# Stick value pages weighed in four 32-column TensorE tiles; masks and forget gates as rows of the low query pass

### Which function is being tuned?

```python
def stick_breaking(q, k, v, qpos, kpos, kvalid):
    z = jnp.einsum('bqhd,bkhd->bhqk', q, k).astype(jnp.float32) / math.sqrt(HEAD_DIM)
    mask = (kpos[None, :] < qpos[:, None]) & kvalid[None, :]
    log_keep = jnp.where(mask, jax.nn.log_sigmoid(-z), 0.0)
    after = lax.cumsum(log_keep, axis=3, reverse=True) - log_keep
    a = jnp.where(mask, jnp.exp(jax.nn.log_sigmoid(z) + after), 0.0)
    return jnp.einsum('bhqk,bkhd->bqhd', a.astype(v.dtype), v)

def forgetting_attn(q, k, v, cq, ck, qpos, kpos, kvalid):
    s = jnp.einsum('bqhd,bkhd->bhqk', q, k).astype(jnp.float32) / math.sqrt(HEAD_DIM)
    s = s + (jnp.swapaxes(cq, 1, 2)[:, :, :, None] - jnp.swapaxes(ck, 1, 2)[:, :, None, :])
    mask = (kpos[None, :] <= qpos[:, None]) & kvalid[None, :]
    p = jax.nn.softmax(jnp.where(mask, s, NEG), axis=-1)
    return jnp.einsum('bhqk,bkhd->bqhd', p.astype(v.dtype), v)
...
    o_sb = stick_breaking(q_sb, k_all[:, :, :H_SB], v_all[:, :, :H_SB], qpos, kpos, kvalid)
    o_fx = forgetting_attn(q_fx, k_all[:, :, H_SB:], v_all[:, :, H_SB:], c[:, past:], c, qpos, kpos, kvalid)
    xs = xs + merge(o_sb, o_fx, g_sb, g_fx, w_out)
    xs = xs + mlp(xs, norm_mlp, w_up, w_down)
```

### Which lines change?

The eight value pages of the stick half are weighed by TensorE in a new job, `("dec_pages", 0)`, in head 9: eight matmuls with 32-column stationary tiles, four to a round, as the forget half had them already, followed by VectorE's selection of each head's row. `weigh_pages` on GpSimd goes. In the scores, the high queries are still held twice against the high and the low keys (three matmuls, one a row). The low queries are now held once, in partitions 0 to 63 of `ql`, one copy for each row of keys, with a second tile of keys, `kx`, whose partitions 0 to 63 hold the high keys of this head again, copied by ScalarE (`keys_again`). Partitions 64 to 127 of `ql` and `kx` hold the masks (as sums of steps over the keys, each switched on for the queries that it concerns) and in forget heads the high and low gate sums, of which VectorE selects the head's pair by a maximum and a minimum with two columns of `sel`. The bfloat16 mask matmul and the gate matmul go: 6 matmuls a head instead of 9 (stick) and 12 (forget). `keys_again(n)` and `queries_low(n)` wait until `scores(n - 1)` has read the buffers.

```diff
+def masked_queries(row):
+
+    t0, t1 = row * ROW, (row + 1) * ROW
+    first, last = SEQ - CORES, SEQ - 1
+    hidden = [q for q in range(OWN) if first - CORES * q >= t1]
+    edge = [q for q in range(OWN) if q not in hidden and last - CORES * q >= t0]
+    return hidden, edge
+
+
+def mask_rows(own_col):
+
+    table = np.zeros((P, N_MASKS), np.float32)
+    table[:, 0:3], table[:, 3:6], table[:, 6:9] = -1.0, 2.0 * T, -1.0
+    for row in range(3):
+        hidden, edge = masked_queries(row)
+        for r, q in zip(MASK_ROWS, edge):
+            table[r, [row, 3 + row, 6 + row]] = own_col[q], q, q
+        if hidden:
+            table[FULL_ROW, [row, 3 + row, 6 + row]] = 2.0 * T, hidden[0], hidden[-1]
+        else:
+            table[FULL_ROW, [3 + row, 6 + row]] = edge[-1] + 1, OWN - 1
+    return table
+
+
+def low_queries(n):
+
+    return n + 1 + max(0, n + 1 - H_FOX)
...
-    9: value_jobs(3, 0, 1) + norm_jobs(5) + value_jobs(3, 1, 5) + [("dec_out", 0)],
+    9: value_jobs(3, 0, 1) + norm_jobs(5) + value_jobs(3, 1, 4) + [("dec_pages", 0)] + value_jobs(3, 4, 5) + [("dec_out", 0)],
...
-def weigh_pages(eng, b, s):
-
-    weights = b["dec_s"][:, 0]
-    first = cache_slot(b, 0)
-    for i, page in enumerate(range(PAGES)):
-        slot, count = unit_arrived(("v", 0, page))
-        x = cache_slot(b, slot)
-        eng.wait_ge(s["cache_in"][slot], count)
-        x3 = x.rearrange("p (h d) -> p h d", d=HD)
-        eng.tensor_tensor(x3, x3, weights[:, page, :].unsqueeze(2).broadcast_to([P, H_FOX, HD]), ALU.mult
-                          ).then_inc(s["weighed"], 1)
-        eng.wait_ge(s["weighed"], i + 1)
-        if i:
-            if i > 1:
-                eng.wait_ge(s["page_sum"], i - 1)
-            eng.tensor_tensor(first, first, x, ALU.add).then_inc(s["page_sum"], 1)
...
-        v=m.buf("v", 2, NBLK, GW), k=m.buf("k", T), ks=m.buf("ks", 2, TZ, dtype=F32R), qs=m.buf("qs", 2, 2, OWN, dtype=F32R), norm=m.buf("norm", NBLK * P), rstd=m.buf("rstd", T),
-        mask_sb=m.buf("mask_sb", TZ, dtype=BF16), mask_fox=m.buf("mask_fox", TZ, dtype=BF16),
-        decay=m.buf("decay", TZ, dtype=F32R), sel=m.buf("sel", H_FOX, dtype=F32R),
+        v=m.buf("v", 2, NBLK, GW), k=m.buf("k", T), ks=m.buf("ks", 2, TZ, dtype=F32R), qs=m.buf("qs", 2, OWN, dtype=F32R), ql=m.buf("ql", 3, OWN, dtype=F32R), norm=m.buf("norm", NBLK * P), rstd=m.buf("rstd", T),
+        kx=m.buf("kx", 2, TZ, dtype=F32R), sel=m.buf("sel", 2, H_FOX),
...
-            if n == 8:
-                pool.wait_ge(s["dec_w"], 1)
-                weigh_pages(pool, b, s)
...
-            act.activation(b["qs"][at, h, 0, :], b["q"][at, p, 0:OWN], ACT.Copy).then_inc(s["qs_hi"], 1)
-            act.activation(b["qs"][other, h, 0, :], b["q"][at, p, 0:OWN], ACT.Copy).then_inc(s["qs_hi"], 1)
+            act.activation(b["qs"][at, h, :], b["q"][at, p, 0:OWN], ACT.Copy).then_inc(s["qs_hi"], 1)
+            act.activation(b["qs"][other, h, :], b["q"][at, p, 0:OWN], ACT.Copy).then_inc(s["qs_hi"], 1)
             if h == 0:
                 keys_ready(p)
             act.activation(b["ks"][at, h, 0:TP], b["k"][at, 0:TP], ACT.Copy).then_inc(s["ks_hi"], 1)
+
+        def keys_again(n):
+
+            h = n % 2
+            if n:
+                act.wait_ge(s["z"], n)
+            act.wait_ge(s["ks_hi"], n + 1)
+            act.activation(b["kx"][0:HD, n // H_FOX, 0:TP], f(b["ks"][h * HD:(h + 1) * HD, h, 0:TP]), ACT.Copy).then_inc(s["kx"], 1)
...
-            first = 0 if fox or not h else 5 if n == 7 else 2
+            first = 0 if fox or not h else {1: 3, 7: 5}.get(n, 2)
...
                 act.activation(b["a"][:, :], b["a"][:, :], ACT.Ln, bias=one[:, :]).then_inc(s["l_done"], 1)
+                if not h:
+                    keys_again(n + 1)
+                if n == 0:
+                    act.wait_ge(s["masks"], N_MASKS)
+                    act.activation(b["kx"][HD:HD + H_FOX, 1, 0:TP], f(b["kx"][0:H_FOX, 1, 0:TP]), ACT.Copy
+                                   ).then_inc(s["decay_hi"], 1)
...
             else:
+                if not h:
+                    keys_again(n + 1)
                 exponent(n)
...
             if new_keys:
+                keys_again(n + 1)
                 keys_high(p + 1, 1)
...
-            dve.wait_ge(s["qs_hi"], 4 * p + 2 * h + 2)
-            for out in (at, other):
-                dve.tensor_tensor(b["qs"][out, h, 1, :], b["q"][at, p, 0:OWN], f(b["qs"][at, h, 0, :]), ALU.subtract
-                                  ).then_inc(s["qs_lo"], 1)
             dve.wait_ge(s["ks_hi"], 2 * p + h + 1)
             dve.tensor_tensor(b["ks"][other, h, 0:TP], b["k"][at, 0:TP], f(b["ks"][at, h, 0:TP]), ALU.subtract).then_inc(s["ks_lo"], 1)
+
+        def queries_low(n):
+
+            p, h = n // 2, n % 2
+            at = slice(h * HD, (h + 1) * HD)
+            three_times = lambda x: x.unsqueeze(1).broadcast_to([HD, 3, OWN])
+            if n:
+                dve.wait_ge(s["z"], n)
+            dve.wait_ge(s["qs_hi"], 2 * n + 2)
+            dve.tensor_tensor(b["ql"][0:HD, :, :], three_times(b["q"][at, p, 0:OWN]), three_times(f(b["qs"][at, h, :])),
+                              ALU.subtract).then_inc(s["q_lo"], 1)
+            if n >= H_FOX:
+                g = n - H_FOX
+                dve.wait_ge(s["masks"], N_MASKS)
+                dve.wait_ge(s["q_lo"], low_queries(n - 1))
+                dve.tensor_scalar(b["ql"][HD:, :, :], f(b["ql"][HD:, :, :]), b["sel"][HD:, 0, g:g + 1], b["sel"][HD:, 1, g:g + 1],
+                                  ALU.max, ALU.min).then_inc(s["q_lo"], 1)
+
+        def mask(which, compare):
+
+            for row in range(3):
+                t0, t1 = row * ROW, min(TP, (row + 1) * ROW)
+                dve.tensor_scalar(b["kx"][HD:, which, t0:t1], ramp[HD:, t0:t1], b["own_col"][HD:, row:row + 1], NEG, compare, ALU.mult
+                                  ).then_inc(s["masks"], 1)
+
+        def query_rows():
+
+            for row in range(3):
+                dve.tensor_scalar(b["ql"][HD:, row, :], ramp[HD:, 0:OWN], b["own_col"][HD:, 3 + row:4 + row], None, ALU.is_ge
+                                  ).then_inc(s["copied"], 1)
+            for row in range(3):
+                dve.wait_ge(s["copied"], 8 + row)
+                dve.scalar_tensor_tensor(b["ql"][HD:, row, :], ramp[HD:, 0:OWN], b["own_col"][HD:, 6 + row:7 + row],
+                                         f(b["ql"][HD:, row, :]), ALU.is_le, ALU.mult).then_inc(s["masks"], 1)
...
+            if not h:
+                queries_low(n + 1)
             if n:
...
-                pe.wait_ge(s["dec_e"], 1)
+                pe.wait_ge(s["dec_e" if job[1] else "dec_w"], 1)
                 for step in range(PAGES * TILE // P):
                     for tile in range(P // TILE):
                         page = step * (P // TILE) + tile
-                        slot, count = unit_arrived(("v", 1, page))
+                        slot, count = unit_arrived(("v", job[1], page))
                         pe.wait_ge(s["cache_in"][slot], count)
                         last = pe.matmul(bank[tile * TILE:(tile + 1) * TILE, :], flat(b["dec_t"][:, :, :])[:, page * H_FOX:page * H_FOX + TILE],
                                          cache_slot(b, slot), start=(step == 0), stop=(step == 1), skip_group_check=True)
@@ -1454,7 +1526,7 @@
                 if half:
                     pe.wait_ge(s["own_value"], 2)
                 else:
-                    pe.wait_ge(s["page_sum"], PAGES - 1)
+                    pe.wait_ge(s["dve_empty"], emptied(("dec_pages", 0)))
                 for a in range(SB_PAIRS):
                     cols = slice(a * P, (a + 1) * P)
                     last = pe.matmul(bank[:, a:a + 1], cache_slot(b, 0)[:, cols], b["ones"][:, 0:1],
@@ -1468,24 +1540,24 @@
                 pe.wait_ge(s["p_raw"], n - 8)
             elif n:
                 pe.wait_ge(s["p_done"], n)
-            else:
-                pe.wait_ge(s["masks"], 2)
             pe.wait_ge(s["ks_lo"], n + 1)
-            pe.wait_ge(s["qs_lo"], 2 * n + 2)
+            pe.wait_ge(s["qs_hi"], 2 * n + 2)
+            for row in range(3):
+                t0, t1 = row * ROW, (row + 1) * ROW
+                pe.matmul(ps[:, row, 0:ROW], b["qs"][:, n % 2, :], b["ks"][:, n % 2, t0:t1], start=True, stop=False,
+                          skip_group_check=True)
+
+            pe.wait_ge(s["kx"], n + 1)
+            pe.wait_ge(s["q_lo"], low_queries(n))
+            if n == 0:
+                pe.wait_ge(s["masks"], N_MASKS)
             if fox:
                 pe.wait_ge(s["decay_lo"], 1)
+                pe.wait_ge(s["decay_hi"], 2)
             for row in range(3):
                 t0, t1 = row * ROW, (row + 1) * ROW
-                z = ps[:, row, 0:ROW]
-
-                for part in range(2):
-                    pe.matmul(z, b["qs"][:, n % 2, part, :], b["ks"][:, n % 2, t0:t1], start=(part == 0), stop=False)
```

(47 more changed lines are left out.)

33 lines of the change are left out of this document (16 added, 17 removed).

### What does the profiler show before the change?

The page is one execution under the profiler, slowest core; times in us unless marked ns, Lnnn a source line. Parts: engine busy times, 40 slices in busy tenths (PEclk is TensorE's granted clock), DMA queues, the critical chain, the costliest instruction groups (busy, mean ns, idle before and its releaser), DMA issues.

```text
span 461.6 us, 8288 instructions; the slowest of 8 cores (457.4 to 461.6 us)
## 1 busy us (share of the span) xinstructions
PE 440.3 (95%) x3496; PEld 406.3 (88%) x3496; DVE 233.1 (50%) x415; ACT 169.0 (37%) x310; POOL 68.2 (15%) x78
## 2 busy tenths in 40 slices
PE   6799999989999999999999999988799999999997
PEld 6697999979888898988989988956499999999997
DVE  3795477667386486485753675738462111101101
ACT  3866352363263455466174155153152111100000
POOL 3005100000310310014954104006000000000000
PEclk9999999999999999999999999999999999999999
DMA  7965492510732582024214206499369999999700
GB/s 179 286 234 131 136 188 80 158 45 1 162 109 74 127 192 71 1 60 173 92 48 113 70 2 196 81 268 206 91 200 301 337 337 319 328 334 338 252 11 13
DMA packets 22197, 73.23 MB, mean 159 GB/s; under 512 B 3292, under 2 KB 4576, under 8 KB 22160
## 3 DMA queue, kind: packets, MB, share of 16 engines
q1 hardware_dynamic: 17152, 55.71, 39.9%
q0 software_dynamic: 4992, 16.99, 14.5%
q10 hardware_dynamic: 16, 0.00, 0.0%
HBM read 63.60 MB, written 9.09 MB: 157 GB/s over the span
## 4 chain that ended last, share of the span: by engine, by line
PE 70%; DVE 11%; ACT 6%; DMA 5%; issue 5%; POOL 1%; SPq 0%; DVEq 0%; ACTq 0%
PE ps L1755 12%; PE ps L1738 12%; PE ps L1327 10%; PE ps L1329 9%; PE ps L1328 9%; PE ps L1525 4%; PE ps L1506 3%; PE ps L1482 2%; DMA sb_raw<-x_all 2%; DMA sb_a<-cache_v,sb_rows 2%; DVE sb_norm L1069 2%; PE ps L1389 2%; PE ps L1368 2%; PE ps L1724 2%; DVE sb_w_lo L932 2%
## 5 line engine op out<-in xcount | busy, mean ns | idle before, releaser
L1327 PE MATMUL ps<-sb_w_hi,sb_h_hi 128*128 128x256 f32 (+3 forms) x240 | 68.7, 286 | 1.7 <-ACT sb_v L668 1.7
L1328 PE MATMUL ps<-sb_w_lo,sb_h_hi 128*128 128x256 f32 (+3 forms) x240 | 67.4, 281 | 0.0
L1329 PE MATMUL ps<-sb_w_hi,sb_h_lo 128*128 128x256 f32 (+3 forms) x240 | 67.3, 281 | 0.0
L1327 PE MATMUL ps<-sb_h_hi,sb_w_hi 128*128 128x348 f32 (+1 forms) x192 | 62.5, 326 | 0.0
L1328 PE MATMUL ps<-sb_h_lo,sb_w_hi 128*128 128x348 f32 (+1 forms) x192 | 61.9, 322 | 0.0
L1329 PE MATMUL ps<-sb_h_hi,sb_w_lo 128*128 128x348 f32 (+1 forms) x192 | 61.7, 321 | 0.0
L1738 PE MATMUL ps<-sb_h,sb_late 128*128 128x129 f32 x512 | 57.5, 274 | 0.0
L1755 PE MATMUL ps<-sb_u,sb_late 128*128 128x129 f32 x512 | 57.4, 274 | 0.0
L1738 PEld LDWEIGHTS ps<-sb_h,sb_late 128*128 128x128 f32 x512 | 57.3, 191 | 0.0
L1755 PEld LDWEIGHTS ps<-sb_u,sb_late 128*128 128x128 f32 x512 | 57.3, 191 | 0.0
L1327 PEld LDWEIGHTS ps<-sb_w_hi,sb_h_hi 128*128 128x128 f32 (+1 forms) x240 | 42.2, 176 | 5.0 <-ACT sb_v L668 1.9
(11 more groups left out here) (256 smaller groups left out, 726.2 us busy)
## 6 DMA issues: line engine op xcount, KB each, us to landing
sb_late<-w_late SPq DMA_DIRECT2D x64, 512.0 KB, 11.1
sb_raw<-w_first SPq DMA_DIRECT2D x22, 512.0 KB, 7.0
k_out<-sb_k POOLq DMA_DIRECT2D x8, 520.5 KB, 6.1
v_out<-sb_v POOLq DMA_DIRECT2D x4, 1024.0 KB, 6.3
sb_raw<-w_late SPq DMA_DIRECT2D x8, 512.0 KB, 4.2
sb_raw<-x_all SPq DMA_DIRECT2D x4, 521.0 KB, 9.1
sb_v<-x_all SPq DMA_DIRECT2D x4, 521.0 KB, 13.1
sb_cache<-w_v SPq DMA_DIRECT2D x1, 528.0 KB, 11.8
```

The lines of the kernel that those rows point to most:

```text
L1327: pe.matmul(out, hi[0], hi[1], start=start, stop=False, skip_group_check=True)
L1328: pe.matmul(out, hi[0], lo[1], start=False, stop=False, skip_group_check=True)
L1329: return pe.matmul(out, lo[0], hi[1], start=False, stop=stop, skip_group_check=True)
```

### How long did it take before?

| | |
|---|---|
| median of 3 runs | 462.23 us (461.71 to 474.74) |
| the profiled execution | 463.35 us |
| its span, slowest core (core 4) | 461.6 us (all cores 457.4 to 461.6) |
| TensorE matmul / weight load busy | 440.3 us (95%) / 406.3 us (88%) |
| VectorE, ScalarE, GpSimd busy | 233.1, 169.0, 68.2 us |
| granted TensorE clock of the cores | 0.989 to 1.0 of full speed |
| chain that ended last | TensorE 70%, VectorE 11%, ScalarE 6%, DMA 5%, issue 5% |
| heads, from the first scores to the MLP | from about 63.5 to 337 us |

### What was expected?

TensorE was taken to set the pace in most stretches from the first scores to the MLP. 8.2 - 2.1 - 2.1 - 0.5 - 1.5 = 2.0 us, put at 3 us for hidden delays: 459.2 us, range 455 to 463.5 us.

### Faster or slower?

New time over old: 1.017, so slower.

The changed kernel took 471.09 us in the median of 4 runs (468.53 to 478.93), the kernel before 462.47 us beside it (461.71 to 474.74). The ratio after to before is 1.017, with a 95% interval of 1.011 to 1.023: slower, by about 8 us. In some executions of either kernel the cores of one die run some per cent longer at a lower granted clock; the ratios leave such executions out, the medians include them. The profiled executions are 468.53 us after and 463.35 us before, 5.2 us apart.

What follows compares the result with a forecast made beforehand.

Steps and rivals of the forecast that it cites:

- ScalarE's second key copy: New copy of the keys, 1.08 us each; mostly fits a wait, but in the chain in heads 3 and 7: 2.1 us lost.
- the page job: Eight 32-column matmuls for the stick pages, in a stretch where TensorE never idles: 2.1 us lost.
- A row: Score stages: two matmuls of 0.16 us make 0.32 us, instead of 0.48 (stick) or 0.64 us (forget).
- the 8.2 us that should count: Shorter scores in about seven stick and five forget heads, 3.4 + 4.8 us, of 11.5 us over all sixteen.
- The scores of head 14: Left out of the gain, with head 15, as lying ahead of the wait for the last value pages.
- GpSimd's weighing: Weighing of the stick value pages, which goes; it was not waited for, so no gain.
- VectorE's low queries: One 64x384 instruction ahead of the key chunks in even heads, 0.5 us, on the path in three stick heads: 1.5 us lost.
- The front: Start of the kernel: loses some 0.5 us in the same way as heads 3 and 7, by the new key copy.
- The rival named in the prediction: ScalarE late by one more copy in each of eight odd heads, 8.6 against 6.1 us: about 465 us; no chance given.

### Why was the prediction wrong?

It forecast 459.2 us, a gain of 3 us, with 455 to 463.5 us as the range. The kernel takes 471.09 us, 1.7% more than the one before (95% interval 1.1 to 2.3%), outside the range. Two steps of the forecast failed. It priced ScalarE's second key copy at its length, 2.1 us in heads 3 and 7; the clock falls behind it, and the copy cost 5.5 us, which together with the page job turns the gain of all cores into nothing. And it had no term for a die on which TensorE's results are released late while GpSimd issues indirect gathers; in the profiled run the steps behind these releases are 6.6 us longer on the slowest core than on the other die, and the slowest core sets the time. (A step is the time from the first score matmul of a head to that of the next; its loss or gain is against the median core of the kernel before.)

**The slowest core: releases that come late on one die.** The sum of the forecast was made for a typical core, and the metric is the slowest of eight. The median core ended at 460.6 us in the profiled run, 1.5 us later than before (459.1); the slowest at 466.8, 5.2 us later than the slowest before (461.6). On the four cores of one die, the first key job of head 10 ended on TensorE while GpSimd was issuing six indirect gathers, and VectorE began to read it 1.7 to 2.2 us after the last matmul, where the other die's cores began at once. TensorE stood idle behind it (1.62 us at one place of the slowest core), and the step from the scores of head 10 to those of head 11 was 0.6 to 1.0 us longer than before on that die and 1.0 us shorter on the other. On the slowest core the wait in head 10, and a second one behind a late release in head 12, were followed by a fall of the granted clock to its half: the step 11 to 12 lost 0.9 us and the step 13 to 14 lost 3.8 us against the other die, of which 2.7 us are the clock (a neighbour that kept it lost that much less). With 1.9 us in step 10 to 11 this makes the 6.6 us.

With all gathers made plain transfers of fixed pages (so that the sample token's attention reads other rows; GpSimd's part of six of them also takes 3.2 us instead of 7.1 to 7.3), the late releases were gone on every core, these steps were as short on all eight cores as on the better die, and the kernel took 470.55 us. A read by ScalarE that falls inside the plain transfers came 0.04 us after its matmul on all 24 cores looked at; inside the indirect ones it was 0.6 to 1.6 us late on the late die. The changed kernel on the same chip had 474.22, 475.00, 490.31 and 493.26 us, and the slowest core of the profiled runs was 2.8 us later (472.5 against 469.7). The kernel before gains little by the same edit (ratio 0.997, interval 0.995 to 1.000). With plain transfers in both kernels the change costs 1.9 us (468.55 to 470.46); with indirect ones it cost 8 us on the first chip. On the second chip the two lower runs of the changed kernel lie only 1.9 to 2.7 us over the median of the kernel before (472.35), so how much of the 8 us is the late releases rests on the steps of the first chip and not on the times of the second. The profiled slowest core is also 2.4 us late at the very start, and that stayed with plain gathers.

The late die is there in the kernel before as well: its four cores have a release of the same job 0.8 to 1.2 us late, and lose nothing. Two things in the change make it cost. The release keeps its distance from the gathers: on the late cores the read comes 2.3 to 2.9 us after the last gather began, before and after, while the job itself now ends 0.5 to 0.7 us after it instead of 1.5 to 1.7, as the forget scores ahead of it are 1.0 us shorter. And VectorE, with 1.0 us of new work on the low queries, has 0.53 us to spare ahead of the third key job of head 10 where it had 1.65. These are read from the rows; no run moved the gathers or the job alone. Why one die is hit, and in other runs the other, stays open.

**The copy, and the clock behind it.** That the second key copy of ScalarE would be lost in heads 3 and 7 was right, and its size, 1.08 us each, nearly: the part of the two losses that went with the copy while the clock held was 0.9 us each. What failed is that the price stopped there. TensorE's wait in head 3 grew from 0.91 to 2.36 us in two pieces with one matmul between, in head 7 from 0.9 to 2.7 us, and the granted clock fell to half behind either on seven of eight cores. The end of head 7 cost 1.0 us on the core that kept the clock, 2.5 on those with a short stretch at half clock, 3.8 on the one with a long stretch. That is the lower level of 1.2 GHz; the Trainium skill, "TensorE: Matmul & The Clock Gate", section "Part 1: The HAM clock gate (the "warmup" mystery)", describes these two levels, with idle time leading to the lower one. This trace agrees: 1.00 before and 0.57 after in the same stretch, with 33 and 17 matmuls. With the waits filled by dummy matmuls the clock stayed at 1.0 and the two heads lost 1.5 and 1.0 us instead of 2.0 and 2.5. In the kernel before, the copy made twice in these two places cost 5.5 us (468.74 against 463.19 us) where two copies are 2.1. In the changed kernel with plain gathers, a copy of 8 columns instead of 1040 (so that stale keys meet the low queries) gave 5.5 us back (470.55 to 465.06). By steps, head 3 lost 0.9 us by the copy and 0.5 by the clock on the median core, head 7 0.9 and 1.5, so 3.8 us where the forecast had 2.1; and four other steps, in which the copy was to fit a wait, gained 2.0 us together when it was short. The term is 5.8 us by the steps and 5.5 by the runs, and was forecast at 2.1. With plain gathers and the short copy, so with both causes out, the kernel is 3.5 us faster than the one before with plain gathers (465.06 against 468.55 us), though the clock still fell in head 7 on five cores.

**The scores.** A row was forecast at 0.32 us and took 0.32 us; where nothing else happens, a stick head gained 0.5 and a forget head 1.0 us, as forecast (0.48 and 0.96). Of the 8.2 us that should count, the eight steps that show a gain by the scores hold 5.0. The copy hid 0.5 to 0.6 us in step 6 to 7 and in two of these eight, 12 to 13 and 14 to 15, which the short copy gave back (these are part of the 2.0 us above). Two of the eight, 7 to 8 and 11 to 12, show only 0.3 us, and no run took that apart. The scores of head 14 were left out as ahead of a wait, and their step gained 1.0 us.

**The page job.** Forecast 2.1 us, in the chain 1.85 us, and 1.4 us when it was taken out. A little too dear, and right in kind: GpSimd's weighing gave nothing when it went.

**VectorE's low queries.** Forecast 0.5 us for one, it took 0.55, but the three stick heads and 1.5 us did not come: the step 2 to 3 lost 0.5 us, of which the short copy gave 0.4 back. With the short copy, what is left that could be VectorE's is 0.4 us (0 to 1), 0.1 (2 to 3) and 0.6 (4 to 5). The second new instruction, 0.48 us in each forget head, was in no term.

**What was not seen.** Head 1 gained 2.0 us on every core, by no term of the sum. Of this 0.5 us are the shorter scores; the rest answers to a wait of TensorE of 1.67 us in the kernel before, for ScalarE's emptying of a value job, which is gone, as the change lets ScalarE empty one more job of head 1 ahead of its key copy. No run undid that alone. The front was forecast at 0.5 us and was -1.4 to +2.4 us, and with plain gathers still -1.2 to +2.9, so that isn't the late releases.

**The rival named in the prediction,** one copy too late in each of eight odd heads, happened in part: in the steps 2 to 3, 6 to 7, 12 to 13 and 14 to 15 the copy took 0.4 to 0.6 us of TensorE's time each, half of what the rival had, and no step between heads 5 and 8 lost time against the kernel before. It had the right engine; its 465 us are 6 us short of the measured time, as it had neither the clock nor the late releases.

On the die without late releases all of this adds up to nothing: -2.0 in head 1 and about -5.0 from the scores, against +4.5 in heads 3 and 7, +1.3 with the page job, +0.7 with the start, the first head and the step 2 to 3, and +0.3 ahead of the MLP. That is the zero of cores 4 to 7; the rest of the loss is the other die, and on it the front, +2.4 us on the slowest core.

### What carries over to other kernels?

A delay of 1 us ahead of an engine that is already waiting isn't priced by its length: where it joins a wait of TensorE, add a stretch at half clock (here 0.5 to 3 us a time), and ask whether the copy can be made on an engine, or at a time, outside that wait. When the metric is the slowest of several cores, make the sum also for a core on which releases come late: look for jobs that end while GpSimd issues indirect gathers, and for how much time the engine that reads them has to spare. A gain spread over sixteen stages and losses in two places are read best as a table of steps from stage to stage, one column for each core.

### What did the runs show of the hardware?

**Late releases.** While GpSimd issued indirect gathers (each 0.95 us, 0.27 us apart), a read by VectorE came 1.7 to 2.2 us after the last matmul that it needed, on the cores of one die of a run: die 0 in two profiled runs with the changed score stages, die 1 in three. In two profiled runs with the score stages of before the job ended later and the read came 0.8 to 1.2 us after it, again on one die alone. In all seven the read on the late die came 2.2 to 2.9 us after the last of the six gathers began. ScalarE's read of the output of head 9 was late on the same cores, by 0.6 to 1.6 us with the changed score stages and 1.9 to 3.6 us with those of before. In the four profiled runs with plain transfers none was seen.

**A third level of the clock.** On the second chip TensorE was granted 0.81 in parts of the MLP on all cores, in both kernels; on the first chip, 1.00 in the same part. Windows with the columns as above: of the changed kernel with plain gathers, core 3, and of the kernel before on the first chip, core 3:

```profile
350.00:355.00 5.00, 5.00 (x40) 5.00 (x40) 1.08 (x4) 1.57 (x6) 0.00 (x0) 0.81 1.00 319
```

```profile
350.00:355.00 5.00, 5.00 (x47) 5.00 (x46) 0.88 (x3) 0.84 (x3) 0.00 (x0) 1.00 1.02 355
```

40 matmuls start in 5 us instead of 47, and the MLP as a whole is 5 to 7 us longer there on nearly all cores (9.7 us at most). The Trainium skill, "TensorE: Matmul & The Clock Gate", section "Part 1: The HAM clock gate (the "warmup" mystery)", names a peak-current limiter that takes a die to 13/16 (0.8125) of the clock once three of its cores run dense matmuls; the figure agrees with 0.81, and the first chip, with all eight cores in the same matmuls, didn't show it there.
